# Rebuilding the query stage, the cache fetches and the mixing of a decoder-layer kernel

**Trace summary.** The page is one execution under the profiler, slowest core; times in us unless marked ns, Lnnn a source line. Parts: engine busy times, 40 slices in busy tenths (PEclk is TensorE's granted clock), DMA queues, the critical chain, the costliest instruction groups (busy, mean ns, idle before and its releaser), DMA issues.

```text
span 418.7 us, 8442 instructions; the slowest of 8 cores (410.9 to 418.7 us)
## 1 busy us (share of the span) xinstructions
PE 399.2 (95%) x3288; PEld 369.5 (88%) x3288; DVE 244.5 (58%) x612; ACT 164.9 (39%) x449; POOL 101.4 (24%) x123
## 2 busy tenths in 40 slices
PE   3898899999999999979999999999999999999997
PEld 3877899999999999978798466799999999999996
DVE  3323576656768677767885255525488888882000
ACT  2103466657777774845348344332121111110000
POOL 2042900690611150555422033211011111110000
PEclk9999899999999999989999999999999999999999
DMA  7999994026233102510000029827688897667910
GB/s 205 323 250 302 312 335 157 0 82 128 64 95 106 43 0 81 173 51 2 19 2 0 2 72 301 331 102 260 265 292 296 298 305 238 205 207 252 287 55 17
DMA packets 15033, 68.19 MB, mean 163 GB/s; under 512 B 2017, under 2 KB 3761, under 8 KB 10833
## 3 DMA queue, kind: packets, MB, share of 16 engines
q1 hardware_dynamic: 13666, 58.01, 43.0%
q0 software_dynamic: 1328, 9.65, 7.3%
HBM read 66.87 MB, written 0.78 MB: 162 GB/s over the span
## 4 chain that ended last, share of the span: by engine, by line
PE 88%; DVE 3%; DMA 3%; ACT 2%; issue 2%; SPq 1%; POOL 0%; DVEq 0%; POOLq 0%
PE banks L670 23%; PE banks L949 10%; PE banks L983 9%; PE banks L957 9%; PE banks L894 4%; PE banks L872 4%; PE banks L817 3%; PE banks L588 3%; PE banks L864 2%; DMA w_own<-in_w_own 2%; PE banks L831 2%; PE banks L661 2%; PE banks L772 2%; PE banks L883 2%; PE banks L614 2%
## 5 line engine op out<-in xcount | busy, mean ns | idle before, releaser
L670 PE MATMUL banks<-wk_hi,c_hi 128*128 128x260 f32 x260 | 58.4, 306 | 0.3 <-DVE q_rot L1325 0.3
L670 PE MATMUL banks<-wk_hi,c_lo 128*128 128x260 f32 x260 | 53.0, 286 | 0.0
L670 PE MATMUL banks<-wk_lo,c_hi 128*128 128x260 f32 x260 | 52.8, 285 | 0.0
L1329 DVE TENSOR_REDUCE d_ss<-sq_d 128x8 f32<-128x512 f32 x65 | 44.4, 682 | 4.2 <-ACT sq_d L1071 1.8
L949 PE MATMUL banks<-h2T,ring 128*128 128x131 f32 x352 | 43.4, 275 | 0.4 <-DVE x1T L1513 0.4
L957 PE MATMUL banks<-h2T,ring 128*128 128x129 f32 x352 | 42.9, 275 | 0.0
L949 PEld LDWEIGHTS banks<-h2T,ring 128*128 128x128 f32 x352 | 41.4, 190 | 0.6 <-DVE x1T L1513 0.6
L1313 DVE TENSOR_TENSOR c_lo<-banks,c_hi 128x256 fp32r<-128x256 f32 x65 | 27.2, 420 | 24.8 <-ACT c_hi L1050 24.6
L957 PEld LDWEIGHTS banks<-h2T,ring 128*128 128x128 f32 x352 | 41.0, 191 | 0.0
L670 PEld LDWEIGHTS banks<-wk_hi,c_hi 128*128 128x128 f32 x260 | 40.1, 192 | 0.7 <-DVE q_rot L1325 0.6
L670 PEld LDWEIGHTS banks<-wk_lo,c_hi 128*128 128x128 f32 x260 | 40.7, 191 | 0.0
(11 more groups left out here) (334 smaller groups left out, 791.2 us busy)
## 6 DMA issues: line engine op xcount, KB each, us to landing
ring<-in_w_gu SPq DMA_DIRECT2D x22, 1024.0 KB, 6.0
ring<-in_w_down SPq DMA_DIRECT2D x16, 704.0 KB, 5.0
x_nat<-in_x_nat SPq DMA_DIRECT2D x8, 512.0 KB, 3.4
xT<-in_xT SPq DMA_DIRECT2D x8, 512.0 KB, 4.3
w_o<-in_w_o SPq DMA_DIRECT2D x7, 512.0 KB, 8.3
w_own<-in_w_own SPq DMA_DIRECT2D x6, 512.0 KB, 10.3
w_uq<-in_w_uq SPq DMA_DIRECT2D x1, 1152.0 KB, 14.5
w_lat<-in_w_lat SPq DMA_DIRECT2D x1, 1152.0 KB, 13.1
```

Of the source, the lines that this page charges most:

```text
L670: last = nc.tensor.matmul(keys_of(t)[:, a, 0:SCORED], x[:, t % 3, ck, :], w[:, ck, a, :], start=(n == 0), stop=(n == len(terms) - 1))
L1329: vec.tensor_reduce(d_ss[:, t, :], sq_d[:, t % 2, :].rearrange("p (h d) -> p h d", d=DN), AX.X, ALU.add).then_inc(s["summed"], 1)
```

**Starting point.**

| | before |
|---|---|
| median of 3 runs | 434.93 us (421.88, 434.93, 465.47) |
| profiled execution: time / span of its slowest core | 420.5 / 418.7 us |
| spans of the 8 cores | 410.9 to 418.7 us |
| busy: PE / PEld / DVE / ACT / POOL | 95% / 88% / 58% / 39% / 24% |
| PE busy in 0 to 20, 20 to 40, 40 to 60 us | 11.33, 18.61, 18.52 us |
| DMA share in the same stretches | 0.86, 0.97, 0.98 |
| PE on the chain that ended last | 88% |

**Task.**

```python
proj = rms_norm(x, g_mix) @ w_in                  # -> u_pool 512, c_q 384, c_kv 256, k_pe 32
q = (rms_norm(c_q, g_q_a) @ w_uq).reshape(..., 8, 96)
q = rms_norm(concat(q[..., :64], rope(q[..., 64:])), qk_gain(g_qn))
# keys of a latent: w_uk gives 64 per head, the rotary 32 are shared; RMS-norm per head
k = rms_norm(concat(ckv @ w_uk, kpe), qk_gain(g_kn))
p = softmax(q @ k.T * scale)                      # prompt: causal; sample: all 8192 + 1
ctx = p @ ckv;  out = ctx @ w_uv                  # per head
x = x + concat(rms_norm(pool_out), rms_norm(attn_out)) @ w_o
x = x + (silu(conv3(h2 @ w_gate)) * (h2 @ w_up)) @ w_down
```

**Modification.**

- Query stage: the swapped rotary columns are put behind each head's 96 in `w_uq`, so that one matmul gives 128 rows; the latent's root is taken out of the latent and multiplied on the finished queries; the row sums of the input are taken by TensorE instead of a VectorE reduction; the inputs come in more, smaller transfers. The Newton step is one instruction shorter.
- The last two own parts load after the first cache block and run after key tiles 3 and 4.
- The absorbed query is computed directly in columns, two heads at a time, instead of in rows that are then copied and transposed.
- Cache blocks 0 and 1 are fetched early, each later one when an older tile is keyed; the later constants wait in the same way. `x_nat` has four buffers.
- Mixing: two heads with interleaved matmuls into the two halves of a bank, `pT` with four buffers. The squares of three of four attention parts are added on VectorE.
- Small steps of the decode softmax move one latent tile later.

```diff
-Q_SUMS_AT, NEW_AT, TOKENS_AT, HALO_AT, ROTARY_AT = 6, 22, 34, 44, 38
+EARLY = QC + 2
+GATHERED = tuple((c % 2, 16 * (c // 2 + 1)) for c in range(CHUNKS))
+LATE_AT = (3, 4)
+Q_SUMS_AT, NEW_AT, TOKENS_AT, HALO_AT, ROTARY_AT = 10, 24, 35, 44, 40
+PT_BUFS = 4
...
 # SyncE, order of the loads
-        for n in range(OC - 1):
+        for n in range(QC):
             own_weights(n)
-        for dst, name in ((w_uq[:], "w_uq"), (w_swap[:], "w_swap"), (q_rope[DN:DH], "q_rope")):
-            sp.dma_start(dst, io[name]).then_inc(s["uq_in"], 16)
+        for g, (h0, n) in enumerate(GROUPS):
+            heads = slice(h0 * P, (h0 + n) * P)
+            ...
+            sp.dma_start(w_uq[:, :, heads], io["w_uq"][:, :, heads]).then_inc(uq_in[g], 16)
+        own_weights(QC)
+        own_weights(QC + 1)
...
-        own_weights(OC - 1)
         sp.wait_ge(*gathered(0))
-        sp.dma_start(w_lat[:], io["w_lat"]).then_inc(s["lat_w_in"], 16)
+        for n in range(EARLY, OC):
+            own_weights(n)
+        sp.wait_ge(s["keyed"], 3)
+        sp.dma_start(w_lat[:], io["w_lat"]).then_inc(uq_in[-1], 16)
...
 # GpSimd
-        pool.wait_ge(s["uq_in"], 48)
-        for c in range(CHUNKS):
-            nc.gpsimd.indirect_dma_start(cache[:, c, :], None, io["cache"], at)...
+        def gather(c, done=None):
+            if c >= 2:
+                pool.wait_ge(*gathered(c - 2))
+            if done:
+                pool.wait_ge(s["keyed"], done)
+            nc.gpsimd.indirect_dma_start(cache[:, c, :], None, io["cache"], at).then_inc(gathered(c)[0], 16)
+        pool.wait_ge(*uq_landed(len(GROUPS) - 1))
+        gather(0)
+        pool.wait_ge(*own_landed(OC - 1))
+        gather(1)
+        gather(2, 6)
...
+        gather(3, 12)
...
+        gather(4, 17)
...
+        gather(5, 29)
+        gather(6, 33)
...
+                gather(7, 43)
...
 # TensorE
-        nc.tensor.matmul(bank(0)[:, 0:UW], ones[:], x_sum[:], start=True, stop=True).then_inc(s["x_summed"], 1)
+        for k in range(DC):
+            last = nc.tensor.matmul(bank(0)[:, 0:UW], ones[:], sq_x[:, k, 0:UW], start=(k == 0), stop=(k == DC - 1))
...
                 for k in range(QC):
-                    nc.tensor.matmul(bank(Q_BANK[g])[0:DH, at], w_uq[:, k, h * DH:(h + 1) * DH], cqn[:, k, :], ...)
-                for k in range(QC):
-                    last = nc.tensor.matmul(bank(SWAP_BANK[g])[pe_rows, at], w_swap[:, k, h * DR:(h + 1) * DR], cqn[:, k, :], ...)
+                    last = nc.tensor.matmul(bank(Q_BANK[g])[:, at], w_uq[:, k, h * P:(h + 1) * P], cq[:, k, :], ...)
...
-        for h in range(NH):
-            row, at = h % 4 * QUAD, h // 4 * RK
-            last = nc.tensor.matmul(bank(2)[row:row + 1, at:at + RK], q_dec[:, h:h + 1], w_ukT[:, h, :], start=True, stop=True)
-        for n in range(4):
-            last = nc.tensor.transpose(bank(7)[:, n * P:(n + 1) * P], q_rows[:, n * P:(n + 1) * P], ident[:])
+        for ck in range(2):
+            for pair in range(NH // 2):
+                last = nc.tensor.matmul(absorbed_cols[:, at:at + 2], w_ukT[:, pair, ck * P:(ck + 1) * P], q_dec[:, pair, :], start=True, stop=True)
...
             keys(t)
+            if t in LATE_AT:
+                own_part(EARLY + LATE_AT.index(t))
...
-            if i == 3:
+            if i == 4:
                 pe.wait_ge(s["topped"], 1)
...
-        def mix(h):
-            for k in range(PT):
-                last = nc.tensor.matmul(bank(6 + hp % 2)[e, 0:DEC], v[:, k, h * DV:(h + 1) * DV], pT[:, n % 2, k, :], ...)
+        def mix_pair(hp):
+            for k in range(PT):
+                for j in range(2):
+                    h, e = 2 * hp + j, slice(j * DV, (j + 1) * DV)
+                    last = nc.tensor.matmul(bank(6 + hp % 2)[e, 0:DEC], v[:, k, h * DV:(h + 1) * DV], pT[:, (h + 1) % PT_BUFS, k, :], ...)
...
-            if n >= 2:
-                mix(n - 2)
+            if n >= 3 and n % 2 == 1:
+                mix_pair((n - 3) // 2)
```

More of the change, by code:

```diff
@@ L148, in newton_rsqrt @@
 def newton_rsqrt(eng, step, out, sums, n, guess, tmp):
-    step(eng.tensor_scalar(out, sums, 1.0 / n, EPS, ALU.mult, ALU.add))
-    step(eng.tensor_tensor(tmp, guess, guess, ALU.mult))
+    eng.tensor_scalar(out, sums, 1.0 / n, EPS, ALU.mult, ALU.add)
+    step(eng.scalar_tensor_tensor(out=tmp, in0=guess, scalar=-0.5, in1=guess, op0=ALU.mult, op1=ALU.mult))
     step(eng.tensor_tensor(tmp, tmp, out, ALU.mult))
-    step(eng.tensor_scalar(tmp, tmp, -0.5, 1.5, ALU.mult, ALU.add))
-    return eng.tensor_tensor(out, tmp, guess, ALU.mult)
+    return eng.scalar_tensor_tensor(out=out, in0=tmp, scalar=1.5, in1=guess, op0=ALU.add, op1=ALU.mult)
 def program(nc, io):
@@ L240, in build @@
     x_stat = [o.place(f"x_{k}", [P, UW]) for k in ("guess", "tmp", "root")]
-    cq, sq_cq, cqn = (o.place(n, [P, QC, T]) for n in ("cq", "sq_cq", "cqn"))
+    cq, sq_cq = (o.place(n, [P, QC, T]) for n in ("cq", "sq_cq"))
     cq_stat = [o.place(f"cq_{k}", [P, T]) for k in ("guess", "tmp", "root")]
+    x_ms, cq_ss, q_scale = (o.place(n, [P, T]) for n in ("x_ms", "cq_ss", "q_scale"))
     q_mean = Area(nc, stat_at, o.at).place("q_mean", [DH, NH, T])
     uq_at = o.at
-    w_uq = o.place("w_uq", [P, QC, NH * DH])
+    w_uq = o.place("w_uq", [P, QC, NH * P])
     over = Area(nc, uq_at, o.at)
     q_guess, q_root = (over.place(n, [DH, NH, T]) for n in ("q_guess", "q_root"))
[L248 to L254, removed]
+    w_ukT = o.place("w_ukT", [P, NH // 2, RK])
+    q_rope, q_rotated = o.place("q_rope", [P, T]), o.place("q_rotated", [DH, NH, T])
+    swap_rope = o.place("swap_rope", [P, T])
     o = Area(nc, mid_at, mid_at + mid_size)
@@ L326, in build @@
     s = {n: sem(n) for n in names}
[L327 to L330, removed]
+    own_in = [sem(f"own_in{n}") for n in range(EARLY + 1)]
+    uq_in = [sem(f"uq_in{g}") for g in range(len(GROUPS))]
+    slot_in = [sem(f"slot_in{n}") for n in range(2)]
+    xT_in, x_nat_in = ([sem(f"{k}_in{n}") for n in range(X_BUFS)] for k in ("xT", "x_nat"))
+    w_o_in = uq_in[0:2]
     ring_in = [sem(f"ring_in{n}") for n in range(RING)]
     block = stack.enter_context(nc.Block(no_gpsimd_drain=True))
-    tile_of = lambda t: cache[:, t // PER, (t % PER) * RK:(t % PER + 1) * RK] if t < TILES else new_lat[:, 0:RK]
-    rotary_keys = lambda t, n: cache[:, t // PER, PER * RK + t % PER * DR:PER * RK + (t % PER + n) * DR] if t < TILES else new_lat[:, RK:LAT]
+    lat_at = lambda k: k * RK + (PER * DR if k >= PER // 2 else 0)
+    tile_of = lambda t: cache[:, t // PER, lat_at(t % PER):lat_at(t % PER) + RK] if t < TILES else new_lat[:, 0:RK]
+    rotary_at = PER // 2 * RK
+    rotary_keys = lambda t, n: cache[:, t // PER, rotary_at + t % PER * DR:rotary_at + (t % PER + n) * DR] if t < TILES else new_lat[:, RK:LAT]
     heads_of = lambda g: GROUPS[g][1] * T
@@ L398, in _ @@
+        for i in range(2):
+            sp.dma_start(xT[i][:], io["xT"][i]).then_inc(xT_in[i], 16)
         for i in range(2, PT):
@@ L576, in _, with own_part @@
     def _(pe):
-        def own_part(n, chunks=range(DC)):
+        def own_part(n):
             if n == 0:
@@ L684, in keys @@
                 last.then_inc(s["scored"], 1)
+        own_part(QC)
+        pe.wait_ge(s["own_squared"], QC + 1)
+        nc.tensor.matmul(dec_sums, ones[0:DH, 0:DH], dec_sq[:], start=True, stop=True).then_inc(s["dec_done"], 1)
+        own_part(QC + 1)
         pe.wait_ge(s["uk_in"], 48)
+        pe.wait_ge(s["dec_ready"], 1)
+        for ck in range(2):
+            for pair in range(NH // 2):
+                at = ck * NH + 2 * pair
+                last = nc.tensor.matmul(absorbed_cols[:, at:at + 2], w_ukT[:, pair, ck * P:(ck + 1) * P], q_dec[:, pair, :], start=True, stop=True)
+        last.then_inc(s["dec_done"], 1)
         pe.wait_ge(s["q_kept"], len(GROUPS))
@@ L916, in _ @@
                 prompt_values(i)
-            if n >= 2:
-                if n == 2:
+            if n >= 3 and n % 2 == 1:
+                if n == 3:
                     pe.wait_ge(s["v_kept"], PT)
-                mix(n - 2)
-        mix(NH - 1)
+                mix_pair((n - 3) // 2)
+        project(3, 0)
+        mix_pair(NH // 2 - 1)
         project(0, 0)
-        pe.wait_ge(s["x_squared"], 2)
-        for j in range(NG):
-            last = nc.tensor.matmul(bank(0)[:, 0:T], ones[:], sq_mix[:, j, :], start=(j == 0), stop=(j == NG - 1))
-        last.then_inc(s["attn_summed"], 1)
+        pe.wait_ge(s["x_squared"], 5)
+        nc.tensor.matmul(bank(0)[:, 0:T], ones[:], stat["attn"][1][:], start=True, stop=False)
+        nc.tensor.matmul(bank(0)[:, 0:T], ones[:], sq_mix[:, NG - 1, :], start=False, stop=True).then_inc(s["attn_summed"], 1)
         pe.wait_ge(s["attn_kept"], NH // 2)
@@ L999, in _ @@
         act.wait_ge(s["xo_in"], 16)
-        run(sq_x[:, :, 0:UW], xo[:], square).then_inc(s["x_squared"], 1)
+        run(sq_x[:, 0:DC // 2, 0:UW], xo[:, 0:DC // 2], square).then_inc(s["x_squared"], 1)
+        act.wait_ge(s["xo_rest_in"], 16)
```

(87 more changed lines are left out.)

203 lines of the change are left out of this document (101 added, 102 removed).

**After the run.** Faster: a run takes 4.1% less time than it did.

The changed kernel took 403.35 us (median of ten runs) against 421.54 us before; the ratio is 0.9588 with a 95% interval of 0.9563 to 0.9613, so 18.2 us less by the medians and 4.1% less by the ratio. Some executions of either kernel run several per cent longer, at a lower granted clock (432 to 465 us in four of the ten before, 418 and 459 us in two of the ten after); the medians hold them, the ratio and its interval do not. The forecast was 404, between 395 and 419.

What follows compares the result with a forecast made beforehand. TensorE was taken to bound the kernel (88% of the chain), with only the first 45 us also hanging on loads. 420.5 less 9.5, 2 and 7 is 402, plus 2 for cache-block waits: 404 us, range 395 to 419.

Steps and rivals of the forecast that it cites:

- Query stage, forecast 9.5 us net: Up to the first key tile: start moves from 44.8 to near 30 or 31 us, 4.2 us return later, net 9.5 us.
- The swapped columns: Query matmuls: the swapped columns cost about 0.8 us a head by pace, so 6.4 us for 8 heads go.
- The second wait for own weights: Query stage: of 8.6 us of waits for own weights, the second, 1.7 us, was expected to go.
- the shorter root chain: Query stage: shortening the root chain was to give 1 us.
- the copy, the transposes and the waits around the absorbed query give about 2 us: Query stage, around the absorbed query: the copy, transposes and waits were to give about 2 us.
- two own parts leave the stage and come back behind the key tiles: Query stage: two own parts, 4.2 us, leave it and come back in full behind key tiles 3 and 4.
- Latents, forecast 2 us: Latents: the 2.5 us wait for the decode maximum goes, as it is asked for one tile later: 2 us.
- Attention, forecast 7 us: Mixing: two heads in different halves run side by side, 8 times 1.93 become 4 times about 2.1: 7 us.
- it just stays busy: Attention: probabilities are normalised 4.3 us after the scores; TensorE has 4.7 us of work in that time.
- 2 us for waits on cache blocks: Whole kernel: 2 us added to the sum for waits on cache blocks, which now come late one by one.

**Why the prediction was right, and where it was not.**

The forecast of 404 us came within 0.7 us of the measured 403.35 (before: 421.54). It named the three places where the time came off; one step failed, most terms were mis-sized, and the errors cancel.

**Main cause.** TensorE bounds this kernel, and the change takes 18.2 us of its work and waits. The largest single piece is the query matmuls: the swapped rotary columns ride along in the same matmul, and the queries of 8 heads take 5.8 us instead of 14.0 on the slowest core (5.4 instead of 13.1 on most others). With them taken in two sets again they took 13.05 us, the first key tile started 6.7 us later and the kernel took 408.72 us. The second piece is the mixing: 32 matmul instructions of two heads in turn take 2.00 us, as 16 of one head did, and with the two heads issued one after the other the attention took 4.8 us more on every core and the kernel 408.95 us. The third is a wait of TensorE for the decode maximum, 4.1 us on the slowest core with the low clock behind it.

**Query stage, forecast 9.5 us net; 7.7 on the slowest core, 6.0 on the median one.** The terms of the forecast add up to 11.1 us (6.4, 1.7 and 3) and to a first key tile at 29.5; its 9.5 is what is left when that tile starts at 31. It started at 32.1 on the slowest core. The terms (an own part is one of seven blocks of 128 columns of the own projection):

- The swapped columns were priced at 6.4 us; the queries got 8.2 us shorter, 0.75 of it a pause. The missed part is the changing between sets of 96 and 32 rows. Within a set instructions start 0.11 us apart whatever its height, before and after; but from one set to the next it took 0.20 us, and mostly 0.14 or 0.19 to its second instruction, about 2.3 us more over 8 heads. The Trainium skill, page "TensorEngine Tiling (Array Packing)", says under Key Properties that changing the tiling mode drains TensorE. The trace fits: the extra time stands at the changes alone, and came back when the sets were split again.
- The second wait for own weights and the shorter root chain were to give 2.7 us. Up to the first query, three own parts moved aside (6.3 us), 7.7 us came off on the slowest core, 1.4 of them for these terms; by the medians only 0.4.
- The step that failed is "the copy, the transposes and the waits around the absorbed query give about 2 us". They were removed, yet from the last query to the first key tile, own parts left out, TensorE took 1.0 us more by the medians (1.2 on the slowest core). Before, the rows of the absorbed query cost 1.04 us and their transposes 0.56, with waits of 0.42, 0.72 and 0.34:

```profile
41.70 1.04 PE L696 MATMUL banks<-w_ukT,q_dec 64*1 64x256 f32 x16 [0.42 <-DVE q_pe L1297]
43.46 0.66 PE L700 MATMUL banks<-ident,q_rows 128*128 128x128 f32 x4 [0.72 <-ACT q_rows L1059]
```

- What came in their place costs as much even with all loads in time. The 16 matmuls of two columns took 1.78 us and the wait for the split latents 1.08, because nothing is left to do between turning the first cache tiles and their keys: with the queries taken in two sets again no core waited for a load there, and the way took 4.2 us against 4.3 before. In the changed kernel the loads come on top, since it reaches this point earlier than its data: 0.92 us for `w_uk` and 0.24 for the first cache block on the slowest core, none to 1.6 us on the others. There the two-column matmuls took up to 2.2 us.
- Then all eight cores fell to the half clock at the first key tiles, while before only two did. The key stage grew by 5.8 us by the medians, where the two own parts placed in it account for 4.2. With matmuls whose result nobody reads put into the waits, the clock stayed at 1.00 and the key stage was 1.7 us shorter.
- That two own parts leave the stage and come back behind the key tiles was counted as neutral. The sum was right, the meaning was not: loaded and run ahead of the first key tile, they made `w_uk` land as late as 35 us, TensorE stand still for up to 4.7 us and the kernel 3.6 us slower than the changed kernel on the same chip (429.59 against 425.97). So about half of what the query matmuls saved hung on this move.

**Latents, forecast 2 us; 4.1 on the slowest core, 2.9 by the medians.** The wait of TensorE for the decode maximum went, as forecast. On the slowest core it was 2.5 us, and the granted clock behind it was low, which cost the other 1.6 (stretch, busy us of PE, PEld, DVE, ACT and POOL, granted clock, DMA share, GB/s):

```profile
182.00:184.00 2.00, 2.00 (x10) 2.00 (x10) 1.08 (x4) 0.00 (x0) 0.00 (x0) 0.50 0.00 0
184.00:186.00 2.00, 2.00 (x12) 1.81 (x11) 0.00 (x0) 0.23 (x1) 0.00 (x0) 0.74 0.00 0
```

Why the wait had been there was not seen: a VectorE instruction of 8 elements took 2.2 to 2.4 us instead of 0.23 where it met GpSimd's splitting of the token tiles, on just the six cores that waited. With the maximum asked for one tile earlier again, one core of eight met it and waited 2.9 us, its latents took 32.9 us and not 28.35, and the kernel took 407.70 us. By chance fewer cores met it in the changed kernel (three), and there the later request hid it.

**Attention, forecast 7 us; 6.2.** The halo scores had shown that matmuls into different parts of the rows run side by side, and the pairs do so fully. The Trainium skill, page "TensorEngine Tiling (Array Packing)", says under Key Properties that different tiles can load weights and multiply in parallel. The trace agrees with 2.00 us for two heads. The overlap saves 7.1 us and not 8 heads less 4 pairs of 1.93, which is 7.7, because the last two heads already followed each other before and took 3.3 us together:

```profile
278.85 3.39 PE L894 MATMUL banks<-pT,v 128*64 128x130 f32 x32
```

The sums on TensorE give 0.5, but TensorE now waits 2.0 us for normalised rows in place of 0.6: "it just stays busy" was too hopeful, a margin of 0.4 us against gaps of 0.5 to 0.9. That makes the 6.2.

**2 us for waits on cache blocks: 0.24.** Fetching a block when an older one is keyed left no wait in the key stage. This term offset the half clock, which had not been foreseen, so the total came out right partly by luck.

**What to carry to other kernels.**

When the engine that bounds a stage gets faster, look at once at what it will then be waiting for: here waits of 0.9 and 0.2 us on loads appeared at once, and moving 1 MB of loads with its 4.2 us of work out of the way was worth 3.6 us. Taking work out is worth only what the new form does not cost again: the copy and the transposes went, but two-column matmuls and an uncovered chain took their place. Work that writes different halves of the output rows should be issued in turn, block by block, and not one half after the other. Read the same wait on every core before explaining it: that it stood on six of eight pointed to two engines meeting, and the one slow instruction on just those six showed it.

**What the runs showed of the hardware.**

- A pause costs more than its length. Where TensorE waited 2.4 us and then 0.9 us in mid-stage, the granted clock of the next 6 us was 0.50 to 0.52 and the stage took 129.4 us instead of 122.7.
- The clock fell to 0.50 after a stretch of short waits, two-column matmuls and transposes. The longest single wait there was 1.1 us; TensorE was counted busy for 1.76 us of 28 to 30 us, still at 1.00, and for 0.92 us of 30 to 32 us, in which it fell. With full matmuls put into the waits it stayed at 1.00 and a key tile took 1.5 us, not 2.8.
- A VectorE instruction on 8 elements in SBUF took 0.23 us alone and 2.2 to 2.4 beside a GpSimd instruction of 1024 elements a row: in all sixteen such meetings in the nine traces it ended 0.03 us after GpSimd's instruction did. Where GpSimd's began 0.07 us or more after it, it took 0.23.
- Matmul instructions in sets of 96 and 32 rows start 0.11 us apart within a set, as with 128 rows, but 0.20 us apart from one set to the next.
- Two runs of 16 matmul instructions, each into one half of the rows, issued without a gap, took 3.3 us, while one such run between other work took 1.93; in turn, the two together took 1.93 as well.
- The first key tile's start differs by up to 5 us between the cores of one run (29.9 to 35.0 us) once the loads are near the path, and the slowest core sets the time.
